# Attention scores in batches of two and three fills, with the third fill in the PV bank and one dense bank, a re-costed scheduler and a reshaped last block

**Trace summary.** The page is one execution under the profiler, slowest core; times in us unless marked ns, Lnnn a source line. Parts: engine busy times, 40 slices in busy tenths (PEclk is TensorE's granted clock), DMA queues, the critical chain, the costliest instruction groups (busy, mean ns, idle before and its releaser), DMA issues.

```text
span 1313.9 us, 27380 instructions; the slowest of 8 cores (1311.1 to 1313.9 us)
## 1 busy us (share of the span) xinstructions
PE 1264.3 (96%) x8146; PEld 594.9 (45%) x8308; DVE 943.1 (72%) x1671; ACT 731.4 (56%) x1082; POOL 529.5 (40%) x880
## 2 busy tenths in 40 slices
PE   5989999999999999999999999999999999999996
PEld 3434444444444444444444444444444444444443
DVE  2488987858678685876858688585885868676377
ACT  4665555555545565654654556465564565555563
POOL 4555533424343342433524334243443334334244
PEclk9999999999999999999999999999999999999998
DMA  9993313323222331222312323131222313221012
GB/s 290 322 254 113 88 55 93 89 49 89 58 77 79 87 89 25 88 83 73 89 41 73 89 74 96 59 87 41 83 87 73 89 43 89 69 76 49 13 70 73
DMA packets 126001, 117.16 MB, mean 89 GB/s; under 512 B 103200, under 2 KB 103200, under 8 KB 125728
## 3 DMA queue, kind: packets, MB, share of 16 engines
q1 hardware_dynamic: 125856, 115.40, 30.8%
HBM read 57.69 MB, written 33.55 MB: 69 GB/s over the span
## 4 chain that ended last, share of the span: by engine, by line
PE 89%; issue 3%; DMA 3%; DVE 2%; POOL 2%; ACT 1%; SPq 1%; POOLq 0%; DVEq 0%; ACTq 0%
PE mm L646 45%; PE mm L657 17%; PE mm L760 15%; PE pv L967 6%; PE sc L911 5%; DMA cst_sb<-cst 1%; DMA out<-xs 1%; DMA xs<-x 1%; DMA xnT<-xhb 0%; PE mm L833 0%; POOL pvs L985 0%; DVE stats L528 0%; DVE PT L951 0%; ACT xhb L855 0%; POOL rstd L538 0%
## 5 line engine op out<-in xcount | busy, mean ns | idle before, releaser
L646 PE MATMUL mm<-xnT,w_in_sb 128*128 128x512 bf16 x2970 | 709.3, 379 | 9.2 <-DVE tz L710 3.7
L646 PEld LDWEIGHTS mm<-xnT,w_in_sb 128*128 128x128 bf16 x3072 | 285.5, 98 | 300.6 <-issue 29.5
L924 ACT ACTIVATE PT<-sc 128x1024 bf16<-128x1024 f32 (+1 forms) x288 | 275.9, 999 | 115.6 <-PE sc L911 110.9
L657 PE MATMUL mm<-w_in_sb,xnT 128*128 128x512 bf16 x996 | 237.9, 379 | 1.9 <-issue 1.1
L760 PE MATMUL mm<-w_out_sb,yT 128*128 128x512 bf16 x929 | 221.5, 379 | 1.9 <-issue 1.3
L967 PE MATMUL pv<-vA,PT 128*128 128x65 bf16 x2240 | 203.3, 193 | 10.8 <-POOL PT L936 3.8
L967 PEld LDWEIGHTS pv<-vA,PT 128*128 128x128 bf16 x2240 | 150.2, 97 | 126.2 <-issue 18.6
L951 DVE TENSOR_TENSOR PT<-PT,etab 128x512 bf16<-128x512 bf16 (+1 forms) x304 | 123.6, 429 | 95.2 <-POOL PT L936 51.9
L985 POOL TENSOR_TENSOR pvs<-pvs,rden 128x256 f32<-128x256 f32 x128 | 100.7, 786 | 193.3 <-DVE rden L984 152.4
L657 PEld LDWEIGHTS mm<-w_in_sb,xnT 128*128 128x128 bf16 x1024 | 95.4, 98 | 105.7 <-issue 9.5
L766 DVE SCALAR_TENSOR_TENSOR xs<-xs,mm 128x512 f32<-128x512 f32 x120 | 82.2, 685 | 70.1 <-PE mm L760 59.1
(11 more groups left out here) (88 smaller groups left out, 1147.1 us busy)
## 6 DMA issues: line engine op xcount, KB each, us to landing
xs<-x SPq DMA_DIRECT2D x64, 512.0 KB, 3.6
out<-xs SPq DMA_DIRECT2D x60, 512.0 KB, 2.8
xs<-w_in SPq DMA_DIRECT2D x20, 512.0 KB, 12.8
g1bc_sb<-w_in SPq DMA_DIRECT2D x4, 512.0 KB, 12.7
b1bc_sb<-w_in SPq DMA_DIRECT2D x4, 512.0 KB, 12.8
vA<-w_in SPq DMA_DIRECT2D x4, 512.0 KB, 13.1
yT<-ytok SPq DMA_TRANSPOSE x128, 2.3
out<-xs SPq DMA_DIRECT2D x8, 256.0 KB, 2.0
```

Source lines behind the costliest of these rows:

```text
L646: P.op("pe", lambda e, i=i, kc=kc: e.matmul(mm[i][:, :], lhsT=w_in_sb[:, kc, c0:c0 + 128], rhs=xnT[:, sl, kc, :], start=(kc == 0), stop=(k ...
L657: P.op("pe", lambda e, i=i, kc=kc, t=t, c0=c0: e.matmul(mm[i][:, :], lhsT=xnT[:, sl, kc, t * 128:(t + 1) * 128], rhs=w_in_sb[:, kc, c0:c0 ...
L924: P.op("act", lambda e, x=x, sp=sp, w=w: e.activation(out=PT[:, sp, :, 0:w], in_=sc[x][:, :, 0:w], func=AF.Exp, scale=0.125), reads=["sc%d ...
```

**Old kernel.**

- median of 3 runs: 1320.6 us (1318.04 to 1542.79)
- profiled execution: 1315.51 us, span 1313.9 us on the slowest core (cores: 1311.1 to 1313.9)
- granted TensorE clock, mean of each core: 0.994 to 0.998
- TensorE (PE) busy: 1264.3 us, 96% of the span
- VectorE (DVE) busy: 943.1 us, 72%
- ScalarE (ACT) busy: 731.4 us, 56%
- GpSimd (POOL) busy: 529.5 us, 40%

**Computes.**

```python
x = layer_norm(x, ln0_g, ln0_b)
proj = x @ w_in                                    # (32, 2048, 4096)
q, k, v, z_a, bg, cg, h, z_c = split(proj, 8)
# each chunk of 64 queries sees its own and the 8 chunks before; softmax(q k / 8 + rel_bias) v
y_att  = chunk_attention(q, k, v, rel_bias) * silu(z_a)
y_conv = bg * causal_conv3(cg * h) * silu(z_c)
x = layer_norm(ALPHA * x + concat(y_att, y_conv) @ w_out, ln_g, ln_b)
```

**Change tried.**

- The score buffers become three of two banks each. The third consists of the third projection bank (mm2) and the bank in which PV adds up (pv); PSUM holds no more than before.
- Each pair of heads gets its scores in a batch of two fills and a batch of three (a first block of a sequence: one batch of three), in the place of batches of two that run on across pairs. That is 8 batches in a block with a predecessor, where there were 10, and 4 where there were 6. In a batch of three the third buffer is filled first.
- The projection units take the third bank only away from batches of three; near them they alternate between two. A small model (place) shifts each batch of three by up to 12 matmuls.
- The scheduler's assumed durations and latencies change: a correction for each engine, a latency that depends on the two engines, longer GpSimd times, a DMA rate that is lower at the start. The zeroing of a corner of PT may go to GpSimd or VectorE.
- The last output projection goes tile by tile, with the eighth chunk of the first tile put behind the seven others of both halves; the last tile is split 512/256/256 and takes its mean and variance from bn_stats on VectorE, in the place of sums on VectorE and a Square on ScalarE, and both halves of its last step run on VectorE.

```diff
 PTE = 0.0
 DYN = True
 SPARE = 0.6
+FRAC = 0.5
+BEFORE = 14
+AFTER = 9
 LU = 2
 PVLAST = [(11.5, (0, 1), 0), (17, (2,), None), (20, (3,), 1)]
 PVPOS = [(11.5, (0, 1), 0), (23, (2,), None), (31, (3,), 1)]
 
-LAT = 0.1
-DMA_MB = 0.3
+HOLD = {"pe": 0.0, "act": -0.09, "dve": -0.08, "pool": 0.17, "sp": 0.0}
+
+
+def lat(a, b):
+    if b == "pe":
+        return 0.145
+    return 0.16 if "pool" in (a, b) else 0.1
+
+
+DMA_MB = 0.31
...
-        self._add(eng, fn, reads, writes, us, us + (0.17 if eng == "pe" else 0.0))
+        self._add(eng, fn, reads, writes, us + HOLD[eng], us + (0.17 if eng == "pe" else 0.0))
...
-                n["alap"] = min(n["alap"], n["at"] + 60.0)
+                n["alap"] = min(n["alap"], n["at"] + 60.0, t + 8.0)
             n["alap"] -= n.get("early", 0.0)
             for d in n["deps"]:
                 succ[d].append(k)
                 nd = nodes[d]
-                gap = 0.0 if n["eng"] == "pe" and nd["eng"] == "pe" else nd["lat"] + LAT + (SLACK if n["eng"] == "pe" else 0.0)
+                gap = 0.0 if n["eng"] == "pe" and nd["eng"] == "pe" else (
+                    nd["lat"] + lat(nd["eng"], n["eng"]) + (SLACK if n["eng"] == "pe" else 0.0))
                 nd["alap"] = min(nd["alap"], n["alap"] - gap)
         left = [len(n["deps"]) for n in nodes]
         ready = [0.0] * len(nodes)
         solid = [0.0] * len(nodes)
-        free = {e: 0.0 for e in ENGS}
+        free = {e: 1.0 for e in ENGS}
...
-                dmaq = max(dmaq, s + 0.9) + n["mb"] / DMA_MB
+                dmaq = max(dmaq, s + 0.9)
+                dmaq += n["mb"] / (DMA_MB if dmaq > 9.5 else 0.235)
...
     NMM = 3
-    mm = [ps("mm%d" % i, [128, 512], F32) for i in range(NMM)]
+    sc = [ps("sc%d" % i, [128, 2, 512], F32) for i in range(3)]
+    mm = [ps("mm%d" % i, [128, 512], F32) for i in range(2)] + [sc[2][:, 0, :]]
     mmb = [m[:, :].bitcast(BF16) for m in mm]
-    sc = [ps("sc%d" % i, [128, 2, 512], F32) for i in range(2)]
-    pv = ps("pv", [128, 2, 2, 65], F32)
+    pv = sc[2][:, 1, 0:260].rearrange("p (a b c) -> p a b c", a=2, b=2)
+    scr = [["sc0"], ["sc1"], ["mm2", "pv"]]
 
     P = Prog()
-    mmc = [0]
+    mmo = list(range(NMM))
+    wide = []
+
+    def pick(ord_, p):
+        for i in ord_:
+            if i < 2 or not any(p - AFTER < w < p + BEFORE for w in wide):
+                break
+        ord_.remove(i)
+        ord_.append(i)
+        return i
 
     def next_mm():
-        i = mmc[0] % NMM
-        mmc[0] += 1
-        return i
+        return pick(mmo, pos_now[0])
...
-    def unit_O_last(b, t, hf):
...
+    def o_last(b):
+        order = (4, 5, 6, 0, 1, 2, 3, 7)
+        pair = [next_mm(), next_mm()]
+        for hf in range(2):
+            o_mm(b, 0, pair[hf], hf * 512, 512, order[:7], True, False)
+        for hf in range(2):
+            o_mm(b, 0, pair[hf], hf * 512, 512, order[7:], False, True)
+            o_sum(b, 0, hf, pair[hf])
+        ln1_last(b, 0)
+        for t in (1, 2):
+            for hf in range(2):
+                i = next_mm()
+                o_mm(b, t, i, hf * 512, 512, order, True, True)
+                o_sum(b, t, hf, i)
+            ln1_last(b, t)
+        t = TPB - 1
+        s = slot_of(b, t)
+        for k, (c0, w) in enumerate(((0, 512), (512, 256), (768, 256))):
+            i = next_mm()
+            o_mm(b, t, i, c0, w, order, True, True)
+            P.op("dve", lambda e, i=i, c0=c0, w=w: e.tensor_tensor(
+                out=xs[:, s, c0:c0 + w], in0=xs[:, s, c0:c0 + w], in1=mm[i][:, 0:w], op=ALU.add),
+                reads=["mm%d" % i, "xs%d" % s], writes=["xs%d" % s], us=t_dve(w))
+            P.op("dve", lambda e, k=k, c0=c0, w=w: e.bn_stats(
+                out=stats0[:, k // 2, k % 2, :], in_=xs[:, s, c0:c0 + w]),
+                reads=["xs%d" % s], writes=["stats0_%d" % (k // 2)], us=t_dve(w))
+        ln1_end(b, t, s)
+
+    def ln1_end(b, t, s):
+        n = b * TPB + t
+        P.op("dve", lambda e: e.bn_aggr(out=mv0[:, 0, :], in_=stats0[:, 0:2, :, :].rearrange(
+            "p u a b -> p (u a b)")[:, 0:18]),
+            reads=["stats0_0", "stats0_1"], writes=["mv0_0"], us=0.22)
+        P.op("pool", lambda e: e.tensor_scalar(out=rstd0[:, 0:1], in0=mv0[:, 0, 1:2], scalar1=LN_EPS,
+                                               scalar2=None, op0=ALU.add),
+             reads=["mv0_0"], writes=["rstd0_0"])
+        P.op("pool", lambda e: e.tensor_tensor(out=rstd0[:, 0:1], in0=rstd0[:, 0:1], in1=nhalf[:, 0:1], op=ALU.pow),
+             reads=["rstd0_0", "nhalf"], writes=["rstd0_0"], us=0.57)
+        P.op("dve", lambda e: e.scalar_tensor_tensor(
+            out=ybuf[:, t, :], in0=xs[:, s, :], scalar=mv0[:, 0, 0:1], in1=g1bc[:],
+            op0=ALU.subtract, op1=ALU.mult),
+            reads=["xs%d" % s, "mv0_0", "g1bc"], writes=["y%d" % t], us=1.28)
+        for h, nm in ((0, "xa"), (1, "xb")):
+            c = slice(512 * h, 512 * h + 512)
+            P.op("dve", lambda e, c=c: e.scalar_tensor_tensor(
+                out=xs[:, s, c], in0=ybuf[:, t, c], scalar=rstd0[:, 0:1], in1=b1bc[:, c],
+                op0=ALU.mult, op1=ALU.add),
+                reads=["y%d" % t, "rstd0_0", "b1bc", "xs%d" % s], writes=["%s%d" % (nm, s)], us=0.75)
+            P.dma("sp", lambda e, c=c: e.dma_start(out=out_d[n][:, c], in_=xs[:, s, c]), "st%s%d" % (nm[1], t),
+                  reads=["%s%d" % (nm, s)], mb=0.25)
...
-        for x, (pair, grp) in enumerate(batch):
+        bank = [2, 0, 1] if len(batch) == 3 else [0, 1]
+        for x, (pair, grp) in zip(bank, batch):
...
-                        reads=["kT%d_%d" % (ks, pair), "qT%d" % pair], writes=["sc%d" % x],
-                        us=n / 2400.0 + 0.002 if hh else (0.194 if x == 0 and coff == 0 else 0.004))
+                        reads=["kT%d_%d" % (ks, pair), "qT%d" % pair], writes=scr[x],
+                        us=n / 2400.0 + 0.002 if hh else (0.194 if x == bank[0] and coff == 0 else 0.004))
                 coff += n
-        for x, (pair, grp) in enumerate(batch):
...
-                reads=["sc%d" % x], writes=both, us=t_act(2 * w))
+                reads=scr[x], writes=both, us=t_act(2 * w))
...
-                    P.op("pool", lambda e, sp=sp, c0=c0: e.memset(PT[0:64, sp, :, c0:c0 + 64], 0.0),
-                         writes=rs, us=0.2)
+                    fn = lambda e, sp=sp, c0=c0: e.memset(PT[0:64, sp, :, c0:c0 + 64], 0.0)
+                    P.any_op({"pool": (fn, 0.2), "dve": (fn, 0.2)}, writes=rs)
...
+    def gated(g):
+        slow.add(id(g))
+        return g
+
+    def place(units, z, lowest):
+        best = None
+        for shift in (0, 2, -2, 4, -4, 6, -6, 8, -8, 10, -10, 12, -12):
+            w = z + shift
+            if w < lowest or w > 8 * len(units) - 4:
+                continue
+            wide.append(base[0] + w)
+            ord_, late = list(mmo), 0.0
+            free = [0.0] * NMM
+            for n, g in enumerate(units):
+                p = 8.0 * n
+                i = pick(ord_, base[0] + p)
+                start = max(p + late, free[i])
+                if p - 8 < w <= p:
+                    late += max(0.0, free[2] - w - late)
+                    free[2] = w + late + 9
+                    start = max(p + late, free[i])
+                late = start - p
+                free[i] = start + 8 + (9.5 if id(g) in slow else 6)
+            late += 0.002 * abs(shift)
+            wide.pop()
+            if best is None or late < best[0]:
+                best = (late, w)
+        wide.append(base[0] + best[1])
+        return best[1]
...
-        nbat = (len(fl) + 1) // 2
-        S = 8 * nu / nbat if nxt is not None else 8 * (nu - LU) / (nbat + 0.3)
+        S = 8 * nu / 4 if nxt is not None else 8 * (nu - LU) / 4.15
         base[0] = pos_now[0]
-        for k in range(nbat):
-            at(k * S, lambda k=k: qk_batch(fl[2 * k:2 * k + 2], b))
         for p in range(4):
-            z = max(n for n, f in enumerate(fl) if f[0] == p) // 2 * S
+            mine = [f for f in fl if f[0] == p]
+            z = p * S
+            if has_prev:
+                at(z, lambda two=mine[:2]: qk_batch(two, b))
+            z += FRAC * S
+            z = place(units, z, p * S + 8)
+            at(z, lambda three=mine[-3:]: qk_batch(three, b))
             for d, tiles, tp in PVPOS if nxt is not None else PVLAST:
...
-    run_units([unit_O_last(nblk - 1, t, hf) for t in range(TPB) for hf in range(2)])
+    run_events(pos_now[0] + 1)
+    o_last(nblk - 1)
```

More of the change, by code:

```diff
@@ L150, in cost @@
             n = nodes[k]
-            return n["choices"][e][1] if n["eng"] is None else n["us"]
+            return n["choices"][e][1] + HOLD[e] if n["eng"] is None else n["us"]
         def urgent(e, s):
@@ L223, in schedule @@
             free[e] = s + us
-            end = s + (us if n["eng"] is None else n["lat"])
+            end = s + (us - HOLD[e] if n["eng"] is None else n["lat"])
             if n["mb"] > 0:
-                dmaq = max(dmaq, s + 0.9) + n["mb"] / DMA_MB
```

(46 more changed lines are left out.)

**Outcome.** Change in run time: +0.22%.

| | before | after |
|---|---|---|
| median of 20 runs | 1317.32 us | 1320.68 us |
| ratio | | 1.0022, 95% interval 1.0014 to 1.0030 |
| profiled execution, span of the cores | 1311.1 to 1313.9 us | 1313.0 to 1320.1 us |

A forecast was written before the change was run, and what follows sets the result against it. The prediction took TensorE to bound the kernel almost everywhere. Its terms, 3.5 + 2.5 + 3 - 3 = 6 us less, from about 1318 us, gave 1312 us, with 1297 to 1326 us eight times in ten.

The forecast's parts named there:

- better durations in the scheduler: Two long windows of TensorE: better assumed durations may win back 2 to 4 of its 14 us of waits.
- The 14 us of waits of TensorE: Two long windows: TensorE busy 531.18 and 534.73 us of 540, so its waits are worth some 14 us in 1080.
- 32 fewer batches at 0.11 us, 3.5 us: Score batches in 16 blocks: two fewer in each, about 0.11 us of start cost per batch, 3.5 us saved.
- Units on two banks near the batches of three lose 3 us: Projection units near 64 batches of three: two banks, emptying shares ScalarE with Exps; 0.05 us lost at each, 3 us.
- The PV bank is empty in time: Before each batch of three: PV ends about 50 matmuls earlier, so its bank should be empty; no time charged.
- The new last block saves 2 to 3 us: Last tile's Square to the end, 7.6 us: statistics and two final half steps on VectorE, smaller last units; 2 to 3 us less.
- The way to the other side: Units near 64 batches of three stall behind Exps about 0.4 us each, 26 us less 9 gained: about 1335 us.

**Why the prediction was wrong.**

**The main cause.** The prediction was 1312 us, 6 us faster; measured were 1320.68 us against 1317.32, 0.2% slower. The step that failed is the gain of 2 to 4 us that was expected of better durations in the scheduler: they cost time. The scheduler's new figures for how long an instruction holds ScalarE (0.09 us less) and VectorE (0.08 us less) cost more than all the rest of the change gave. With these two corrections set to zero and everything else kept, the kernel took 1302.8 and 1303.1 us, some 17 us less than the change as it was made and 1.0% less than the kernel before on the same chip (1316.56 us), and TensorE's idle time from 100 to 640 and from 640 to 1180 us fell from 17.0 to 3.0 us on a core with nearly all records.

**How shorter holds cost time.** VectorE's figure is not wrong as a duration. Back to back on VectorE, a multiply of 0.68 us is followed after 0.60 us (the trace has one at 321.82 us and the next instruction at 322.42), and the new table says just that. But each added 0.08 us had been a margin. Without it the scheduler puts a 1.2 us step that nothing waits for yet right ahead of the multiply by which VectorE empties the bank of unit h (a projection of the convolution branch), the bank that a batch of three then needs. The traces have that order 11 times on a core in the change, once before it, and never with the two corrections at zero. By the scheduler's rule the step should still just fit; on the chip the batch waits. In one such block GpSimd took 1.67 us for a multiply for which the table plans 0.75 us and holds the engine 0.92 us; the zeroing behind it came late, VectorE stood idle for 0.99 us, and the batch of three waited 0.93 us for the multiply. Ten of the blocks have such a wait, 10.4 us together. With the multiply moved 3 us forward in VectorE's order, and the bank still shared, the waits were gone and the kernel took 1311.9 us. So the order is shown to cost 8 to 9 of the some 17 us. Of the others, 3.8 us are two waits of PV matmuls for GpSimd's zeroing, which are also gone with the corrections at zero; the rest was not traced to single steps. That the shorter holds bring this order is shown by the run without them, in which nothing else was changed; that the step just fits by the scheduler's rule, and that GpSimd's delay is what makes VectorE late on the chip, was read from the program and from the trace of one block and not tried by itself. Whether VectorE's figure or ScalarE's does it was not tried either.

**Step by step.**

- *"Better durations in the scheduler may win back 2 to 4 of the 14 us."* This step failed, in its sign. It took better durations for a better order. With the old batches the same re-costing, with the new last block, took 1363.5 us, 3.6% slower. What failed with the new batches are the shorter holds: with them set back, the change is at 0.990 of the kernel before, and the batches alone at 0.996, so the other new figures and the new last block together would be worth some 8 us; no run has them apart.
- *The 14 us of waits of TensorE in the stretches from 100 to 640 and from 640 to 1180 us.* They were read on a core with missing matmul records. A core with 3529 matmuls to 3527 weight loads had 3.3 us of idle time in the same 1080 us before the change. There was hardly anything to win back.
- *32 fewer batches at 0.11 us, 3.5 us.* The mechanism was right and the term too small. The chain's 0.54 us for a batch of 0.43 us of columns leaves out the time in front of it: from the start times on a core with nearly all records, the first score matmul comes 0.10 us later than the column time in front of it would have it (the last of 28 matmuls in front of it started at 708.10 us, its 0.216 us of columns end at 708.31, and the batch began at 708.41). The start cost is 0.54 - 0.43 + 0.10 = 0.21 us, the same for batches of two fills before and after, and for 32 batches 6.7 us. The batches and the shared bank alone, with the old figures and the old last block, took 1311.3 us, 0.4% or 5.4 us faster (ratio 0.9959, 0.9943 to 0.9975). The Trainium skill, "TensorEngine Tiling (Array Packing)", section "Key Properties", says that a change of the tiling mode drains TensorE; the score matmuls work on 64 rows and the others on 128, and the 0.21 us agrees with it, though no run here tells such a drain from another cost at the start of a batch.
- *Units on two banks near the batches of three lose 3 us.* About right for the batches alone: there TensorE's idle time in those two stretches was 6.1 us on a core with nearly all records, and 3.3 us before.
- *The PV bank is empty in time.* Right: of the waits of score batches only one of 0.6 us was for the emptying of the PV bank.
- *The new last block saves 2 to 3 us from the Square of the last tile to the end.* Wrong in place. The stretch from the first emptying of V in the last block to the last matmul fell from 73.5 to 71.3 us (means over the cores), which holds the batches' part too (72.4 us with the batches alone), but from the last matmul to the end it is 11.3 us, and was 11.0. The statistics now wait on VectorE behind the tile before (its 1024-wide step took 1.94 us where the program reckons 1.28), and GpSimd's first step of the last tile took 1.31 us for one number per partition.
- *The way to the other side: units on two banks stall near each of 64 batches of three by 0.4 us.* The place was right, the victim and the reason were not. The batch itself waited, in ten places, for VectorE's queue and not for the Exps. With the shared bank kept free for three matmuls longer ahead of a batch of three, the wait went to the projection units, and the kernel took 1324.4 us.

With the zeroing of PT back on GpSimd alone the time was 1323.8 us and the waits stayed, so the zeroings that the change moved to VectorE are not the cause.

**What to carry to other kernels.**

A duration table for a static schedule needs a margin for what the table does not hold, by this trace the time in which two engines hold each other up; figures that match the trace more closely can take that margin away, and the order then slips where a buffer has been shared. Before a change of cost figures is put together with another change, run each alone: here the one alone was 0.4% faster and the other alone, with the new last block, 3.6% slower. And compare matmul with weight load counts before idle time of TensorE is read from a core.

**What the runs showed of the hardware.**

GpSimd's time for the same instruction depends on what VectorE does. In the kernel after, its copy of two numbers per partition took 0.18 us in most places and 1.18 us at 315.16 us, where it began 0.13 us behind a 1.25 us VectorE instruction with two tensors from SBUF, and it ended 0.06 us behind that one. Ten of the 64 copies on that core began so, 0.12 to 0.13 us behind that VectorE step, and all ten took 1.17 to 1.18 us; those that began within 0.03 us of the start of such a step took 0.18 us. Its 128x256 multiply took 0.61 us at the least and 1.67 us at the most; the mean was 0.79 us before and 1.04 us after:

```profile
L1058 POOL TENSOR_TENSOR pvs<-pvs,rden 128x256 f32<-128x256 f32 x128 | 132.4, 1035 | 215.4 <-DVE rden L1057 167.0
```

The Trainium skill, "SBUF — State Buffer", section "Who interferes with whom", says that a VectorE instruction with two SBUF inputs contends with a GpSimd instruction that reads SBUF, and that the order of issue decides which of the two blocks. The copy's 1.18 us agrees with it.
